# Choosing 256 keys for each sample token: a search over score bits on 128 partitions in place of 32 rounds of eight maxima

**Profile.** How to read it: one execution, slowest core, us unless ns; L and a number is a source line. 1 busy time by engine, 2 the same in 40 slices (tenths; PEclk the granted TensorE clock), 3 DMA queues, 4 the chain that set the end, 5 groups by cost and what they waited for, 6 DMA issues and landing times.

```text
span 1920.7 us, 34572 instructions
## 1 busy us (share of the span) xinstructions
PE 1878.5 (98%) x14365; PEld 1754.3 (91%) x14365; DVE 1138.9 (59%) x1679; ACT 579.8 (30%) x798; POOL 837.5 (44%) x704
## 2 busy tenths in 40 slices
PE   6999999999999999999999999999999999999997
PEld 5779999999898999999999999999999999987775
DVE  4468875888567778777776578878111411153333
ACT  4334442332333433343333221112222411132223
POOL 2220005556554554555454344445665444344442
PEclk9999999999999999999999999999999999999999
DMA  9993436343544223332333333173775665544333
GB/s 341 373 286 105 116 117 165 105 109 96 149 146 142 73 76 94 92 83 71 98 79 97 114 89 89 46 242 111 194 244 168 199 207 177 166 148 140 104 106 132
DMA packets 332903, 273.04 MB, mean 142 GB/s; under 512 B 9291, under 2 KB 275719, under 8 KB 331479
## 3 DMA queue, kind: packets, MB, share of 16 engines
q1 hardware_dynamic: 317055, 236.69, 41.3%
q10 hardware_dynamic: 10624, 18.06, 3.2%
q0 software_dynamic: 5120, 16.77, 2.6%
HBM read 255.16 MB, written 16.80 MB: 142 GB/s over the span
## 4 chain that ended last, share of the span: by engine, by line
PE 88%; DVE 4%; DMA 2%; issue 2%; ACT 2%; POOL 1%; SPq 0%; DVEq 0%; ACTq 0%; POOLq 0%
PE acc L1830 59%; PE ps L2374 9%; PE ps L1880 3%; PE acc L1880 3%; PE ps L1843 1%; PE acc L1814 1%; PE ps L2150 1%; PE ps L2025 1%; PE ps L2166 1%; PE ps L2138 1%; POOL wlo L604 1%; PE ps L2315 1%; PE acc L2365 1%; PE ps L2071 1%; PE ps L2213 1%
## 5 line engine op out<-in xcount | busy, mean ns | idle before, releaser
L604 POOL TENSOR_TENSOR wlo<-raw,whi 128x512 fp32r<-128x512 f32 (+1 forms) x556 | 716.4, 1318 | 863.0 <-ACT whi L725 862.9
L1830 PE MATMUL acc<-act_hi,whi 128*128 128x260 f32 (+1 forms) x3040 | 655.0, 291 | 5.2 <-DVE act_lo L1168 2.6
L1830 PE MATMUL acc<-act_hi,wlo 128*128 128x260 f32 (+1 forms) x3040 | 643.0, 287 | 0.0
L1830 PE MATMUL acc<-act_lo,whi 128*128 128x260 f32 (+1 forms) x3040 | 642.3, 287 | 0.0
L1830 PEld LDWEIGHTS acc<-act_hi,whi 128*128 128x128 f32 x3040 | 477.1, 189 | 25.0 <-issue 16.8
L725 ACT CAST whi<-raw 128x2048 fp32r<-128x2048 f32 (+1 forms) x139 | 251.7, 1811 | 804.8 <-PE acc L1830 580.9
L1830 PEld LDWEIGHTS acc<-act_lo,whi 128*128 128x128 f32 x3040 | 476.0, 188 | 0.7
L1830 PEld LDWEIGHTS acc<-act_hi,wlo 128*128 128x128 f32 x3040 | 475.8, 188 | 0.0
L2374 PE MATMUL ps<-whi,act_hi 128*128 128x512 f32 x256 | 101.7, 397 | 0.0
L2374 PE MATMUL ps<-whi,act_lo 128*128 128x512 f32 x256 | 101.1, 395 | 0.0
L2374 PE MATMUL ps<-wlo,act_hi 128*128 128x512 f32 x256 | 101.0, 394 | 0.0
(11 more groups left out here) (371 smaller groups left out, 2871.5 us busy)
## 6 DMA issues: line engine op xcount, KB each, us to landing
raw<-in_w_in SPq DMA_DIRECT2D x91, 1024.0 KB, 5.8
ring<-in_w_ada SPq DMA_DIRECT2D x32, 1024.0 KB, 10.7
raw<-in_w_a_proj SPq DMA_DIRECT2D x16, 1024.0 KB, 8.0
gate_unit<-in_w_ada SPq DMA_DIRECT2D x16, 1024.0 KB, 7.0
raw<-in_w_out SPq DMA_DIRECT2D x16, 1024.0 KB, 5.1
raw<-in_w_in SPq DMA_DIRECT2D x28, 512.0 KB, 5.1
raw<-in_w_b_proj SPq DMA_DIRECT2D x16, 512.0 KB, 3.9
big<-mb_dram SPq DMA_DIRECT2D x5, 1040.0 KB, 9.0
```

The lines of the kernel that those rows point to most:

```text
L604: return nc.gpsimd.tensor_tensor(wlo[p][:, a:b], raw[p][:, a:b], whi[p][:, a:b].bitcast(F32), ALU.subtract)
L1830: last = mm(o, w, x[:, k, s], start=(k == 0 and n == 0), stop=(k == kt - 1 and n == 2))
```

**Starting point.**

| | before |
|---|---|
| median of 3 runs | 1921.31 us (1920.24 to 1923.16) |
| profiled execution, its own time | 1922.5 us |
| profiled execution, span in the trace | 1920.7 us |
| TensorE (PE) busy | 1878.5 us, 98% |
| VectorE (DVE) busy | 1138.9 us, 59% |
| GpSimd (POOL) busy | 837.5 us, 44% |
| ScalarE (ACT) busy | 579.8 us, 30% |
| granted clock of TensorE, mean | 0.997 |
| chain that ended last: PE / DVE / DMA / issue | 88% / 4% / 2% / 2% |

**Reference program.**

```python
def _indexer_topk(qi, wi, ki, q_pos, topk):
    s = jnp.einsum('bqhd,bsd->bqhs', qi, ki)
    score = jnp.einsum('bqh,bqhs->bqs', wi, jax.nn.relu(s))
    ...
    _, idx = lax.top_k(score, topk)
    valid = idx <= q_pos[None, :, None]
    return idx, valid

def _sample_attention(q, k, v, qi, ki, wi, cache_k, cache_v, cache_kidx, page_table):
    ...
    topk = min(TOPK_MAX, (past + t) // 4)           # 256
    idx, valid = _indexer_topk(qi, wi, ki_all, q_pos, topk)
    k_sel = _paged_rows(cache_k, page_table, k, idx)
    v_sel = _paged_rows(cache_v, page_table, v, idx)
    return _gathered_attention(q, k_sel, v_sel, valid)
```

**Patch.** The scores go through DRAM into a layout of 128 partitions, one for each page of 128 keys of each sample (the last page of a sample has its new key as well). Instead of finding maxima, VectorE fixes two bits of the 256th largest score in each head: it compares all scores with three candidates and counts, TensorE adds the counts of a sample's 16 partitions by one small matmul, and the sums tell the next two bits. In the pooling branch the keys above the bound are counted, each partition lists its chosen places by 17 rounds of maxima over 129 numbers, the lists are stored, and 16 indirect DMAs of one number a partition fetch the row numbers by position in the list. All 32 old rounds, the arithmetic on their indices and the two transposes of row numbers are gone.

```diff
@@ VectorE, each head @@
-            step(v.max(max8[0:NB], a))
-            if not first:
+            if first:
+                dve.wait_ge(S("tables_landed"), 14 * 16)
+                count_over(first_candidates)
+            else:
                 prob_low(h)
-            step(v.max_index(idx8[:], max8[0:NB], a))
-            chain.count(v.tensor_copy(idxS[:, bass.ds(8 * h, 8)], idx8[:]))
-            step(v.match_replace(a, max8[0:NB], a, TAKEN))
+                dve.wait_ge(S("total_ready"), h)
+                if second:
+                    first_bits()
+                else:
+                    two_bits(h - 2)
+                next_candidates(h - 1)
+                count_over(candidates.bitcast(F32))
...
+        def count_over(bounds):
+            wide = [P, 3, KEYS]
+            step(v.tensor_tensor(over[:], scores[:].unsqueeze(1).broadcast_to(wide),
+                                 bounds.unsqueeze(2).broadcast_to(wide), ALU.is_ge))
+            v.tensor_reduce(count3, over[:], AX.X, ALU.add).then_inc(S("count_ready"), 1)
...
+        def two_bits(n):
+            step(v.tensor_scalar(reached, ps[:, 3, 0:3], float(TOPK_S), None, ALU.is_ge))
+            step(v.tensor_reduce(gain, reached, AX.X, ALU.add))
+            step(v.tensor_tensor(gained, gain, step_unit[:, bass.ds(n, 1)], ALU.mult))
+            step(v.tensor_tensor(found, found, gained, ALU.bitwise_or))
@@ TensorE, each head @@
+        def totals(hp1):
+            pe.wait_ge(S("pt_dve"), hp1)
+            pe.wait_ge(S("count_ready"), hp1)
+            mm(ps[:, 3, 0:3], same_sample, count3, start=True, stop=True).then_inc(S("total_ready"), 1)
...
             transpose_prob(h)
-            tile(Q_C + h, 1, N_C + h)
+            tile(Q_C + h, 1, N_C + h, between=lambda part: totals(h) if part == 1 else None)
+            pe.wait_ge(S("count_ready"), h + 1)
             values(h)
             logits(h)
@@ VectorE, pooling branch @@
+            if g == 0:
+                count_at_bound()
...
-                for x in LATE_ROUNDS[j]:
-                    late_round(x)
+                if j == 0:
+                    chosen_places()
+                if j == 2:
+                    list_places()
@@ VectorE, pooling projection @@
-            if n % 2 == 0 and n // 2 < KT - LATE_IN_D:
-                late_round(LATE_IN_D + n // 2)
-            if n == 9:
-                positions()
-            if 10 <= n < 14:
-                add_pages(range(4 * n - 40, 4 * n - 36))
@@ TensorE, pooling branch, after tile j of the gate @@
                 pe.wait_ge(S("pooled_ready"), 2 * g + 2)
+                if j == 0:
+                    pe.wait_ge(S("count_ready"), HEADS + 1)
+                if j in (1, 3):
+                    pe.wait_ge(S("rows_ready"), j)
@@ GpSimd @@
+        def sample_rows_of_cache():
+            pool.wait_ge(S("pages_landed"), 2 * 16)
+            pool.wait_ge(S("rows_ready"), 4)
+            for b in range(NB):
+                for hf in range(2):
+                    nc.gpsimd.indirect_dma_start(
+                        rowT[:, hf, b:b + 1], None, list_dram,
+                        bass.IndirectOffsetOnAxis(ap=list_at[:, hf, b:b + 1], axis=0),
+                        bounds_check=P * LIST - 1, oob_is_err=False).then_inc(S("rows_landed"), 16)
...
-        with pool.Fori(Q_D + 1, Q_E) as q:
+        for q in range(Q_D + 1, Q_E):
             lo(q, 0)
             lo(q, 1)
+            if q == Q_D + 5:
+                sample_rows_of_cache()
```

More of the change, by code:

```diff
@@ L82 @@
 SUMS, COMBS = 4, 7
-LATE_ROUNDS = [(0,), (1, 2), (3,), (4, 5), (6,), (7, 8), (9,), (10,)]
-LATE_IN_D = 11
+KEYS = P + 1
+LIST = 136
+RANK_CONSTS = 4 * P + KEYS + 1 + 15 + 3
+LOW, OUT_OF_CACHE = -3.3e38, 1e6
 A11, S1, S2, A12, S3, A22, S4 = range(7)
@@ L162, in build @@
     xs = at("xs", A1, [NB, D])
-    scoreS = at("scoreS", A1, [NB, PAST + 8])
+    scoreS = at("scoreS", A1, [NB, PAGES, KEYS])
     ys = at("ys", A1, [NB, D])
+    rank_consts = at("rank_consts", A1, [P, RANK_CONSTS])
+    scores = at("scores", A1 + 2656, [P, KEYS])
+    over = at("over", A1 + 3200, [P, 3, KEYS])
+    place = at("place", A1 + 4768, [P, KEYS])
+    places = at("places", A1 + 5312, [P, LIST])
+    list_rows = at("list_rows", A1 + 5856, [P, LIST], U32)
+    first_of = at("first_of", A1 + 6400, [P, P])
+    below_chosen = at("below_chosen", A1 + 6912, [P, P])
+    list_of = at("list_of", A1 + 7424, [P, P])
+    step_bits = at("step_bits", A1 + 7936, [P, 48], U32)
+    rank_bits = at("rank_bits", A1 + 8128, [P, 16], U32)
+    rank = at("rank", A1 + 8192, [P, 16])
     A2 = A1 + 8256
@@ L260, in build @@
     corr_rows = at("corr_rows", Z + 5216, [P, 512])
-    idxS = at("idxS", TAIL + 1664, [NB, TOPK_S], U32)
-    idx8 = at("idx8", TAIL + 2688, [NB, 8], U32)
+    list_at = at("list_at", TAIL + 1664, [P, 2, NB], U32)
     rowT = at("rowT", TAIL + 2752, [P, 2, NB], U32)
-    ptf = at("ptf", TAIL + 2816, [NB, PAGES])
-    pti = at("pti", TAIL + 2880, [NB, PAGES], I32)
+    page_of = at("page_of", TAIL + 2880, [P, 1], I32)
     ksel = [at("ksel0", Z + 5216, [P, 2, 512]), at("ksel1", A2 + 12 * 2080, [P, 2, 512])]
     vsel = [at("vsel0", Z + 9312, [P, 2, 512]), at("vsel1", A2 + 14 * 2080, [P, 2, 512])]
-    rowf = at("rowf", A1, [NB, 6, 256])
     kselT = at("kselT", A1, [P, KVH, 256])
@@ L313, in build @@
     vS = misc[:, 480:512].rearrange("p (k b) -> p k b", b=NB)
+    same_sample = rank_consts[:, 0:P]
+    chunk_before = rank_consts[:, P:2 * P]
+    all_ones = rank_consts[:, 2 * P:3 * P]
+    list_first = rank_consts[:, 3 * P:4 * P]
+    place_value = rank_consts[:, 4 * P:4 * P + KEYS]
+    lane_of = rank_consts[:, 4 * P + KEYS:4 * P + KEYS + 1]
+    step_unit = rank_consts[:, 4 * P + KEYS + 1:4 * P + KEYS + 16]
+    first_candidates = rank_consts[:, 4 * P + KEYS + 16:4 * P + KEYS + 19]
+    found, flipped, gained, candidates = rank_bits[:, 0:1], rank_bits[:, 1:2], rank_bits[:, 2:3], rank_bits[:, 3:6]
+    count3, reached, gain, row_base = rank[:, 0:3], rank[:, 3:6], rank[:, 6:7], rank[:, 7:8]
+    sums4, missing, chosen = rank[:, 8:12], rank[:, 12:13], rank[:, 13:14]
     acc = [ctx.enter_context(nc.psum_tensor(f"acc{p}", [P, 2, 512], F32)) for p in range(2)]
@@ L323, in build @@
     early_cols = ps[:, 2, 0:9 * EARLY].rearrange("p (e b) -> p e b", b=9)
+    score_dram = nc.dram_tensor("score_dram", (NB, PAGES, KEYS), F32).ap()
+    list_dram = nc.dram_tensor("list_dram", (P * LIST, 1), U32).ap()
     att_dram = nc.dram_tensor("att_dram", (HEADS, P, SEQ), F32).ap()
@@ L480, in _ @@
         sp.dma_start(out["v_s"], stok[:, 1, :]).then_inc(S("out_front"), 16)
+        sp.wait_ge(S("si_q"), 5)
+        sp.dma_start(score_dram, scoreS[:]).then_inc(S("tables_landed"), 16)
+        sp.wait_ge(S("tables_landed"), 10 * 16)
+        sp.dma_start(scores[:], score_dram.rearrange("b c i -> (b c) i")).then_inc(S("tables_landed"), 16)
+        sp.dma_start(rank_consts[:], t["k_rank"]).then_inc(S("tables_landed"), 16)
+        sp.dma_start(step_bits[:], t["k_bits"].bitcast(U32)).then_inc(S("tables_landed"), 16)
+        sp.dma_start(page_of[:], t["page_table"].rearrange("b (n o) -> (b n) o", o=1)).then_inc(S("tables_landed"), 16)
         with sp.Fori(2, HEADS) as h:
@@ L505, in _ @@
             sp.dma_start(out["pool_s"][:, STATE - 1, 256 * g:256 * g + 256], sstage[:]).then_inc(S("out_pool"), 16)
-        sp.dma_start(pti[:], t["page_table"]).then_inc(S("pt_landed"), 16)
         sp.wait_ge(S("mix_mm"), 8)
@@ L700, in select_values @@
             select(vsel, t["cache_v"], b, vsel_new, vsel_landed)
-        pool.wait_ge(S("rows_ready"), 2)
+        pool.wait_ge(S("rows_landed"), 2 * NB * 16)
         select_keys(0)
@@ L989, in _ @@
                 act.wait_ge(S("attn_evac"), HEADS + 1)
+            if g == 1:
+                act.wait_ge(S("rows_ready"), 2)
+                act.dma_start(list_dram.rearrange("(p n) o -> p (n o)", n=LIST), list_rows[:]
+                              ).then_inc(S("pages_landed"), 16)
             for j in range(2):
@@ L1417, in sample_quarter @@
             dve.wait_ge(S("si_hr"), n + 1)
-            v.tensor_copy(scoreS[:, 512 * n:512 * n + 512], ps[0:NB, 1, :]).then_inc(S("si_q"), 1)
+            v.tensor_copy(scoreS[:, 4 * n:4 * n + 4, 0:P], ps[0:NB, 1, :].rearrange("b (c i) -> b c i", i=P)
+                          ).then_inc(S("si_q"), 1)
         dve.wait_ge(gate_stored[0], 16 * (PAIRS + PLAIN // 2))
@@ L1445, in _ @@
         step(last)
+        v.memset(scoreS[:, 0:PAGES - 1, P:KEYS], LOW)
         sample_quarter(3)
@@ L1450, in _ @@
         dve.wait_ge(S("si_hr"), 5)
-        step(v.tensor_copy(scoreS[:, PAST:PAST + 1], ps[0:NB, 1, 0:1]))
+        v.tensor_copy(scoreS[:, PAGES - 1, P:KEYS], ps[0:NB, 1, 0:1]).then_inc(S("si_q"), 1)
         step(v.memset(qSm[:], 0.0))
@@ L1467, in prob_low, with first_bits, next_candidates, body_c @@
                             ).then_inc(S("pt_dve"), 1)
-        def body_c(h, first=False):
+        def count_over(bounds):
```

(125 more changed lines are left out.)

**Outcome.** Slower: a run takes 3.7% more time than it did.

The changed kernel takes 1993.87 us (median of 4 runs, 1989.17 to 1995.13) against 1921.87 us before. The ratio is 1.0371, with a 95% interval of 1.0358 to 1.0384: 72 us slower. The profiled execution took 1995.13 us, with a span of 1993.3 us and a mean granted clock of 0.986 (0.997 before).

What follows compares the result with a forecast made beforehand. The prediction took TensorE to bound the kernel where the change acts, busy for 98% of the span. Its terms summed as 1921 - 4 + 46 + 3 + 2 + 5 = 1973 us; it predicted 1972 us, between 1946 and 1986.

Steps and rivals of the forecast that it cites:

- That the rounds of maxima lay off the path: Where the change acts: TensorE is busy 98% of the span, so the 32 rounds, about 7 us of VectorE each, are hidden.
- The wait in a head: Middle of each second tile: TensorE stands still about 2.9 us, 3.1 with small matmul and restart; 46 us over fifteen heads.
- surcharge of 3 us for the first head: In the first head, whose probabilities come late, the wait may add a few more us, say 3.
- The gathers: Sixteen gathers of row numbers hold GpSimd 21 us in all; the weight split behind them comes some 5 us late for TensorE.
- The start of the pooling branch: In the pooling part, ahead of the first mixing product: the count at the bound adds 2 us.
- The credit of 4 us: Without the maxima, TensorE's wait of about 2.5 us at the first gathered keys and two transposes of row numbers go.

**Why the prediction was right about the cause and too low in the time.**

**The main cause.** The change put a matmul that adds counts into the middle of each head's second tile, behind a wait for the low part of the probabilities on VectorE. TensorE, which was never idle in that stage before (416.8 us busy of 416.8), stands still for 2.6 us in each of 15 heads, 39.2 us, and the clock halves behind six of these waits. With the matmul asked for after 12 of the tile's 16 blocks instead of 8, and nothing else altered, the kernel took 1941.5 us instead of 1993.9: 52.4 of the 72 us. Of the rest, the gathers of row numbers are some 9 us, the start of the pooling branch 6 and the added matmuls 4.

**That the rounds of maxima lay off the path** was right. With the waits removed the head stage took 420.5 us although VectorE worked 68 us less in it than before.

**The wait in a head**, forecast as about 2.9 us, 46 us over the heads with the matmuls and restarts, was right in the mechanism and nearly in the size. It was 39.2 us of waits, 2.6 each, and 3.7 us for the matmuls; some 3.7 us more, 0.25 a head, are left over for the restarts when the slow clock below is taken off the 55.6 us by which the stage grew, and were not measured by themselves. That these add to 46.6 is in part luck, because the wait was shorter than forecast and the matmul with its restart dearer. A surcharge of 3 us for the first head was not needed: that head waited 2.6 us like the others.

**Where the sum failed: every wait was priced at its own length.** The forecast took a standstill of 2.9 us to cost 2.9 us and work to go on at full speed behind it. The granted clock fell to 0.50, 1.2 GHz, behind six of the fifteen waits, for 3.4 us each. Pairs of matmuls start 0.43 us apart there instead of 0.24, so each stretch costs some 1.5 us, and the six some 9 us. A run that filled the waits with 22 superfluous matmuls a head held the clock at 1.00 through all heads and was 12.5 us faster than the changed kernel, 8.9 us of it in the heads. At the gathers the clock fell during the wait and stayed at 0.50 for the first 5.1 us of work, which cost some 2.3 us.

The Trainium skill describes this in its page "TensorE: Matmul & The Clock Gate", section "HAM oscillation — how this bites in real kernels": pauses between bursts of matmuls let the clock drop, and the loss is half of the time spent throttled. The traces here come near the half where TensorE works through the slow stretch (13 or 14 of 48 matmuls are missing from 5.5 us, of which 3.4 were slow, so some 45%). The pauses of the page's example are longer, about 3 to 5 us; here 2.6 us led to a slow stretch in six heads and not in the other nine, so equal waits need not have equal consequences.

**The gathers**, forecast at 5 us: the mechanism was right, the size was not. The wait was 7.2 us, and with the slow clock behind it the stage grew by 10.1 us; issuing them four at a time brought 9.2 us back.

**The start of the pooling branch**, forecast at 2 us: the wait for the count at the bound is 2.5 us, but another of 1.7 us was overlooked. It is for the transfer of the pooling state and lies ahead of the last sum of counts. The clock falls behind both, for 3.4 us each, the second time in the stage that follows; the stage grew by 6.2 us.

**The credit of 4 us** for rows that are ready sooner was wrong. The wait at the first keys was 2.5 us and is 2.6 us: it is the gather of the keys that TensorE waits for, not the numbers of their rows. The whole rest of the kernel behind gained 1.2 us.

**The range** reached to 1986 us, 8 us under the measured time. By stages, in front of and in the heads the kernel lost 8.5 us more than forecast, at the start of the pooling branch 4, at the gathers 5, and 3 of the credit were missing: some 20 us over the forecast's sum of 1973. The slow clock is the largest part of them, an estimated 14 us: 9 in the heads, 2.3 behind the gathers, and 1.5 for each of the two slow stretches that are new at the start of the pooling branch.

**What to carry to other kernels.**

An engine that is never idle has no room for a wait in the middle of its work: before putting a dependent step there, line up the other engine's timeline with the very block where the step would stand; here four blocks of 0.72 us decided over 52 us. When a forecast has TensorE stand still for some microseconds, add a term for a slower clock behind it (here 9 us over fifteen waits, 0.6 us a wait), and look at the granted clock of the stretch behind each wait, since busy shares and the list of waits do not show that loss. Taking 170 us of work from an engine that was not on the path earned next to nothing here; what it cost was the new dependencies that the lighter form brought.

**What the runs showed of the hardware.**

- Waits of 2.6 us, alike to a tenth, were followed by a granted clock of 0.50 in six heads and of 1.00 in nine. In the run with the gathers spread out the waits are alike, 39.1 us in all, but eight heads have a slow stretch. The four executions of the changed kernel had mean granted clocks of 0.986 to 0.990, and the one with the lowest took 1995.1 us, the one with the highest 1989.2 us.
- In the wait of 7.2 us behind the gathers the granted clock fell while TensorE stood still (0.51 in the last 5.2 us of the wait), and it stayed at 0.50 for 5.1 us of work; behind one of the waits of 2.63 us it fell 1.7 us after work had begun again.
- 330 matmuls that compute nothing new, 0.12 us each, made the kernel 12.5 us faster when they took the place of waits.
- An indirect DMA that fetches one number of four bytes for each of 128 partitions holds GpSimd as long as one that fetches whole rows of keys: 1.00 us, with 0.30 us to the next, in both.
